# Gate groups in pairs at every second unit, and the token axis innermost in the second weighting

### What is the reference?

```python
def peer_ffn(h, w_pq, sub_keys, expert_u, expert_v):
    q = (h @ w_pq).reshape(B, S, PEER_HEADS, 2, PEER_DQ // 2)
    scores = jnp.einsum('bshpd,hpkd->bshpk', q, sub_keys)
    top_s, top_i = lax.top_k(scores, K)                  # 16 per half key
    ...
    best_s, best_pos = lax.top_k(cand_s, K)              # 16 of 256 sums
    expert_idx = jnp.take_along_axis(cand_i, best_pos, axis=-1)
    gate = jax.nn.softmax(best_s, axis=-1)
    def retrieve(args):
        hc, ic, gc = args
        a = jnp.einsum('cd,chkd->chk', hc, jnp.take(expert_u, ic, axis=0))
        w = gc * jax.nn.gelu(a, approximate=False)
        return jnp.einsum('chk,chkd->cd', w, jnp.take(expert_v, ic, axis=0))
```

### Which lines change?

The number of groups started per unit of the first pass goes from 2, 1, 1, 1 (2 where u mod 4 is 1) to 2 at odd units and none at even ones, with 3 where u mod 8 is 1. So the 25 units 33 to 57 start 30 groups where they started 32, and two are left for unit 58. In the second pass, units 0 to 30 go from 2, 1, 1, 1, ... to 2 at even units and none at odd ones. The view that `weigh` walks is no longer turned for half 1: the eight tokens are the inner axis in both halves (they are neighbours in the activations, and 64 values apart in the product).

```diff
     def pace(u):
-        return 2 if u % 4 == 1 else 1
+        return 3 if u % 8 == 1 else 2 if u % 2 else 0
+
+    def second_pace(v):
+        return 2 if v % 2 == 0 else 0
...
             for v in range(64):
                 if v < 31:
-                    for g in plan.step(1 if v else 2)[0]:
+                    for g in plan.step(second_pace(v))[0]:
                         gate(1, g)
                 if v == 31:
                     while plan.left():
-                        for g in plan.step(1)[0]:
+                        for g in plan.step(2)[0]:
                             gate(1, g)
...
             product = psum(key)[:, :].rearrange("p (t j) -> p j t", t=8)
-            if half:
-                v, product = (x.rearrange("p j t -> p t j") for x in (v, product))
...
             for v in range(64):
                 if v < 31:
-                    gate_step(l, 1, *plan.step(1 if v else 2))
+                    gate_step(l, 1, *plan.step(second_pace(v)))
                 if v == 31:
                     while plan.left():
-                        gate_step(l, 1, *plan.step(1))
+                        gate_step(l, 1, *plan.step(2))
```

### Where does the old version spend its time?

How to read it: one execution, slowest core, us unless ns; L and a number is a source line. 1 busy time by engine, 2 the same in 40 slices (tenths; PEclk the granted TensorE clock), 3 DMA queues, 4 the chain that set the end, 5 groups by cost and what they waited for, 6 DMA issues and landing times.

```text
span 2797.0 us, 39921 instructions
## 1 busy us (share of the span) xinstructions
PE 2730.3 (98%) x16374; PEld 2329.9 (83%) x16374; DVE 2110.5 (75%) x3134; ACT 1390.8 (50%) x1630; POOL 211.2 (8%) x172
## 2 busy tenths in 40 slices
PE   7999999999999999999999999999999999999998
PEld 6778888788888888888888888897888888888887
DVE  7777887765555579998889955546699989799655
ACT  4645446554465455554443444565555544434443
POOL 0210002000023001200000000030012100000000
PEclk8999999999999999999999999999999999999999
DMA  8757866455554355554455555543455544455554
GB/s 314 262 196 296 311 251 228 154 207 201 186 197 138 136 179 188 189 181 166 168 181 178 181 190 191 212 151 136 166 181 192 184 166 168 164 196 179 182 196 143
DMA packets 76069, 537.41 MB, mean 192 GB/s; under 512 B 8560, under 2 KB 8944, under 8 KB 12656
## 3 DMA queue, kind: packets, MB, share of 16 engines
q1 hardware_dynamic: 75888, 534.86, 54.4%
HBM read 527.48 MB, written 7.34 MB: 191 GB/s over the span
## 4 chain that ended last, share of the span: by engine, by line
PE 67%; issue 22%; DVE 7%; ACT 3%; DMA 1%; POOL 1%; SPq 0%; POOLq 0%; DVEq 0%; ACTq 0%
PE banks L453 19%; PE banks L461 9%; PE banks L552 7%; PE banks L554 7%; PE banks L562 7%; DVE wlo L1559 3%; PE banks L526 2%; PE banks L528 2%; PE banks L537 2%; ACT whi L1049 2%; PE banks L496 1%; PE banks L498 1%; PE banks L508 1%; PE banks L992 1%; PE banks L592 1%
## 5 line engine op out<-in xcount | busy, mean ns | idle before, releaser
L1049 ACT ACTIVATE whi<-raw 128x2048 fp32r<-128x2048 f32 x438 | 839.1, 1916 | 981.2 <-issue 758.1
L1559 DVE TENSOR_TENSOR wlo<-raw,whi 128x2048 fp32r<-128x2048 f32 x438 | 1011.2, 2309 | 279.1 <-ACT whi L1049 278.6
L453 PE MATMUL banks<-ht,whi 128*128 128x512 f32 x2848 | 694.6, 393 | 5.3 <-DVE big L1657 2.8
L453 PEld LDWEIGHTS banks<-ht,whi 128*128 128x128 f32 x2848 | 520.9, 188 | 107.5 <-issue 3.6
L552 PE MATMUL banks<-whi,ht 128*128 128x512 f32 x1152 | 459.5, 399 | 13.7 <-DVE ht L1647 9.2
L554 PE MATMUL banks<-whi,ht 128*128 128x512 f32 x1152 | 452.6, 393 | 0.0
L461 PEld LDWEIGHTS banks<-ht,wlo 128*128 128x128 f32 x2848 | 365.0, 191 | 14.4
L461 PE MATMUL banks<-ht,wlo 128*128 128x256 f32 x2848 | 369.2, 283 | 0.0
L562 PE MATMUL banks<-wlo,ht 128*128 128x512 f32 x1152 | 287.7, 389 | 1.3 <-DVE wlo L1559 1.3
L552 PEld LDWEIGHTS banks<-whi,ht 128*128 128x128 f32 x1152 | 218.7, 190 | 59.6 <-issue 15.0
L554 PEld LDWEIGHTS banks<-whi,ht 128*128 128x128 f32 x1152 | 218.6, 190 | 44.1
(11 more groups left out here) (281 smaller groups left out, 3355.6 us busy)
## 6 DMA issues: line engine op xcount, KB each, us to landing
raw<-in_pu SPq DMA_DIRECT2D x128, 1024.0 KB, 4.9
raw<-in_pv SPq DMA_DIRECT2D x128, 1024.0 KB, 4.9
raw<-in_win SPq DMA_DIRECT2D x52, 1024.0 KB, 5.0
big<-in_wmod SPq DMA_DIRECT2D x28, 1024.0 KB, 6.3
raw<-in_wgate SPq DMA_DIRECT2D x22, 1024.0 KB, 5.1
raw<-in_wup SPq DMA_DIRECT2D x22, 1024.0 KB, 5.4
raw<-in_wdown SPq DMA_DIRECT2D x22, 1024.0 KB, 4.9
raw<-in_wmod SPq DMA_DIRECT2D x20, 1024.0 KB, 5.1
```

Source lines behind the costliest of these rows:

```text
L453: m = e.matmul(bank[b + n], h[:, q, c[n]], M.both[:, q * 512:(q + 1) * 512], start=q == 0, stop=False, skip_group_check=True)
L1049: e.activation(whi(j), slot[u][0], ACT.Copy).then_inc(*hi.mark(j))
L1559: e.tensor_tensor(wlo(j), slot[u][0], whi(j).bitcast(F32), ALU.subtract).then_inc(*lo.mark(j))
```

### How long did it take before?

| | us |
|---|---|
| median of 3 runs (lowest, highest) | 2799.71 (2794.06, 2801.83) |
| span of the profiled execution | 2797.0 |
| PE busy | 2730.3 (98%) |
| DVE busy | 2110.5 (75%) |
| ACT busy | 1390.8 (50%) |
| line 2214 (`weigh`), 128 instructions | 127.1, mean 1.004 |
| line 2214 in 1275 to 1300 us (half 0 of layer 0), 5 instructions | 3.32 |
| line 2214 in 1500 to 1525 us (half 1 of layer 0), 4 instructions | 5.31 |

### Did it help?

The kernel needs nearly the same time, 0.22% more.

| | before | changed |
|---|---|---|
| median of 13 runs each (lowest, highest), us | 2798.27 (2794.06, 2805.16) | 2803.97 (2801.27, 2808.41) |
| ratio to before, 95% interval | | 1.0022 (1.0014 to 1.0029) |
| span of the profiled execution, us | 2797.0 | 2802.2 |
| PE busy, us | 2730.3 | 2729.4 |
| DVE busy, us | 2110.5 | 2067.3 |

The kernel became slower by 0.22%, or 5.7 us between the medians, though DVE has 43 us less to do and PE does the same products.

The account below looks back on a forecast made before the run. The prediction took PE to bound both stretches that the change touches. Pairing's 12 us less unit 58's 7.3 made 4.7 us off 2799.7, so 2795 us, with a range of 2787 to 2804.

Parts of the forecast that it names:

- Unit 58 loses 3.6 us a layer: End of the first pass's groups: PE waits for five groups' one-hots in a row, 3.6 us a layer, 7.3 in all.
- Pairing saves 0.16 us a place in the first pass and 0.27 in the second: Both passes: fewer changes to gate products and back, 12 places at 0.16 and 15 at 0.27 a layer, 12 us less.
- The groups of three at units 33, 41 and 49 come in time: First pass: threes should just be in time, since PE needs the third group only after two products; no loss.
- The shorter weighting brings nothing: Half 1's weighting: 1.33 us to about 0.66 frees some 40 us of DVE, which PE wasn't waiting for; nothing gained.
- the balance of 12 less 7.3: Whole kernel: 12 us saved by pairing less 7.3 us lost at unit 58, 4.7 us off 2799.7.
- the way to the other side: Pairing brings only 6 us, threes come 1.61 us late, costing 9.7 atop unit 58's 7.3: near 2811 us; slower had 0.11.

### Why was the prediction wrong?

The main cause of the slowdown is the end of the first pass's groups. A unit is a block of 1 MB of weights that all tokens are multiplied with; a group is the gate matrix of eight tokens, for which DVE writes one-hot rows, PE makes 16 short products of them, and DVE multiplies (weights) the activations with the result. The new pace starts only 30 of 32 groups by unit 57, three of them at unit 57 itself, so five groups are finished in one go ahead of unit 58's own products, while PE waits for DVE. That unit took 14.0 and 14.3 us in the two layers where five groups on time would have made 8.0: 12.3 us lost, against about 9 us that the change gives back elsewhere. With only the pace altered so that unit 58 holds two groups, it took 7.0 us and the kernel 2791.3 us, 12.7 us less than as changed and 0.29% (0.18 to 0.40) less than before.

The prediction forecast 2795 us, 4.7 us less than before; measured were 2804.0 us, 5.7 more than the 2798.3 of the kernel before. Point by point:

- *Unit 58 loses 3.6 us a layer, because PE waits for five groups' one-hots in a row.* The place and that wait were right, and the size was the step that failed: 6.0 and 6.3 us. The reckoning followed DVE's one-hots (1.61 us a group, which held) and let PE go on at once and at full speed. The largest term that it put at nothing is the clock: after 6 us with PE working only 2.24, the granted clock was at about half, so the unit's long products took 5.22 us instead of 3.65; with the waits filled by constant products they took 3.75, and the unit became 1.6 us shorter in one layer and 1.9 in the other. The Trainium skill, in "TensorE: Matmul & The Clock Gate" (Part 1, the HAM clock gate), describes PE's clock as throttled by default and released by activity; the trace agrees, with a granted clock of 0.52 right behind the waits and 1.00 with them filled. Besides, the fifth group must wait for the accumulator of the first, whose weighting DVE does only after all one-hots: its products began 0.67 us after its own last one-hot, those of the second to fourth 0.06 to 0.15 us after theirs. And the first one-hots began 0.56 us ahead of unit 57's low products, where the kernel before, from which the start was taken, had 1.15. A slip in the forecast hid part of this: it had PE through with five groups without a wait near 1383.9, but the two groups of the kernel before were done at 1383.00, and three more at its own 0.43 make 1384.3.
- *Pairing saves 0.16 us a place in the first pass and 0.27 in the second, 12 us in all.* A place is one change of PE from a unit's products to gate products and back. This was mis-sized too, mostly in the second pass: the pairs gave 3.0 us in the first pass and 4.2 in the second, 7.2 in all. The 0.27 came from counting products in stretches of 25 us, which made a unit without groups 5.36 us; by the starts of like products it is 5.44, one group adds 0.607 and two add 1.073, so a place costs 0.14. In the first pass it is 0.13 by the same reading (0.16 came from a two-group unit of 6.59 us that was unit 58, where others took 6.63).
- *The groups of three at units 33, 41 and 49 come in time.* Right: the units behind them, which hold their products, took 7.10 us, and PE didn't wait. With threes at twice as many units it was the same.
- *The shorter weighting brings nothing, as PE works without a break.* Nearly right: alone it made the kernel 0.9996 (0.9987 to 1.0005) times as long, which can't be told from no change. The traces show one place where PE had waited for DVE, 0.70 us in the third unit of the second pass, and 0.8 us a layer gained there, which makes the gain 9 us with the pairs. The weighting itself did fall, from 1.33 to about 0.69 us. The Trainium skill's "Vector Engine (DVE) Microarchitecture Reference" (section 5.2) says of SBUF that a port runs at its full rate only where runs of two or more neighbouring words follow each other; the trace agrees, as the old walk went through the activations, which lie in SBUF, at steps of 1 KB and took twice the time.

So the balance of 12 less 7.3 became 9 less 12.3, which makes the kernel 3.4 us slower by the traces; what makes up the rest of the measured 5.7 isn't shown. With the gain as it was and the tail as forecast, the kernel would still have come out faster by 1.6 us: the size of the tail turned the sign. Of the way to the other side that the prediction named, one half came near, pairs that bring 6 us (they brought 7.2); the other, threes that come late, is not what happened.

### What carries over to other kernels?

When work is regrouped into larger portions, count what is left at the deadline: here the last portion had nothing to run beside it, and its waits were paid in full. Price such a tail not by the producer alone but by all that it holds up: the buffers that come free only behind it, and PE's clock if it stands idle between short bursts. And read small costs from the distance between the starts of like instructions, not from how many fall into a window.

### What did the runs show of the hardware?

- PE's granted clock fell to its lower level although no single wait was longer than 1.50 us: in one layer four waits of 0.23 to 1.50 us, with bursts of about 0.6 us between them, were followed by long products at 0.52 of the clock; in the other it had fallen after waits of 0.23, 1.06 and 0.98. With three of the waits filled by constant products it stayed at 1.00.
- Changing from a unit's products to a burst of 16 short ones and back costs PE 0.13 to 0.14 us beyond the burst itself: one burst adds 0.59 to 0.61 us to a unit, a second right behind it 0.47.
- The weighting reads its accumulator 64 words apart in the new walk and still takes half the time of the old one (0.69 us against 1.33), which read it in order but went through the activations at 1 KB steps.
